# Moving splits, copies, a table load and PSUM banks between the front and the experts of a hierarchical MoE encoder layer

**Trace summary.** One profiled execution on the slowest core, in us unless ns is written; L12 is line 12 of the kernel. 1 busy time (PEld: TensorE's weight loads), 2 busy tenths in 40 slices (PEclk: granted clock), 3 DMA queues, 4 the chain that ended last, 5 costly groups with the idle time before them and its releaser, 6 DMA issues.

```text
span 1366.5 us, 19228 instructions
## 1 busy us (share of the span) xinstructions
PE 1260.3 (92%) x7198; PEld 1032.7 (76%) x7199; DVE 708.9 (52%) x896; ACT 632.9 (46%) x856; POOL 351.5 (26%) x295
## 2 busy tenths in 40 slices
PE   5999899999999999899999998599999999999970
PEld 4888767788879888767788877477788878778860
DVE  4233367321566333367321566677746575874556
ACT  4232466422323222476422323577645565774445
POOL 0532000000110332000000110257735554884330
PEclk9999999999999999999999998699999999999995
DMA  6842200034364222200024364479977887996326
GB/s 214 265 130 93 93 1 2 1 97 150 100 239 155 93 93 93 93 1 2 1 93 151 98 244 153 149 228 312 343 217 227 294 266 232 323 345 219 92 48 247
DMA packets 65339, 211.74 MB, mean 155 GB/s; under 512 B 14359, under 2 KB 14871, under 8 KB 64471
## 3 DMA queue, kind: packets, MB, share of 16 engines
q1 hardware_dynamic: 50492, 178.32, 38.1%
q0 software_dynamic: 12192, 24.00, 7.1%
q10 hardware_dynamic: 2592, 8.53, 1.6%
HBM read 200.13 MB, written 34.25 MB: 172 GB/s over the span
## 4 chain that ended last, share of the span: by engine, by line
PE 75%; DVE 8%; issue 5%; ACT 4%; DMA 3%; POOL 3%; SPq 0%; ACTq 0%; POOLq 0%; DVEq 0%
PE banks L702 20%; PE banks L704 20%; PE banks L703 20%; PE banks L868 2%; PE banks L832 2%; DMA moe_raw<-in_expert_w 2%; PE banks L903 2%; DVE moe_lo L1405 2%; PE banks L910 2%; PE banks L985 1%; PE banks L843 1%; POOL gated L602 1%; PE banks L736 1%; ACT moe_hi L1251 1%; PE banks L1010 1%
## 5 line engine op out<-in xcount | busy, mean ns | idle before, releaser
L1251 ACT ACTIVATE moe_hi<-moe_raw 128x2048 fp32r<-128x2048 f32 x102 | 195.1, 1917 | 54.7 <-PE banks L704 31.2
L1424 DVE TENSOR_TENSOR wlo<-raw,whi 128x2048 fp32r<-128x2048 f32 (+1 forms) x52 | 116.0, 2231 | 184.5 <-ACT whi L1094 184.5
L1405 DVE TENSOR_TENSOR moe_lo<-moe_raw,moe_hi 128x2048 fp32r<-128x2048 f32 x86 | 195.0, 2290 | 19.8 <-ACT moe_hi L1251 19.7
L702 PE MATMUL banks<-xT,whi 128*128 128x512 f32 x448 | 175.9, 393 | 0.0
L703 PE MATMUL banks<-xT,whi 128*128 128x512 f32 x448 | 175.5, 392 | 0.0
L704 PE MATMUL banks<-xT,wlo 128*128 128x512 f32 x448 | 175.4, 391 | 0.0
L602 POOL TENSOR_TENSOR gated<-gated,kqv 128x512 f32<-128x512 f32 x16 | 25.4, 1602 | 496.6 <-DVE kqv L1566 496.6
L702 PE MATMUL banks<-moe_lo,xeh 128*128 128x512 f32 x368 | 146.7, 399 | 4.9 <-DVE xel L1788 3.1
L702 PE MATMUL banks<-wlo,xT 128*128 128x256 f32 (+1 forms) x448 | 135.4, 302 | 13.2 <-DVE wlo L1424 13.2
L703 PE MATMUL banks<-moe_hi,xeh 128*128 128x512 f32 x368 | 145.0, 394 | 0.0
L704 PE MATMUL banks<-moe_hi,xel 128*128 128x512 f32 x368 | 144.9, 394 | 0.0
(11 more groups left out here) (262 smaller groups left out, 2317.9 us busy)
## 6 DMA issues: line engine op xcount, KB each, us to landing
moe_raw<-in_expert_w SPq DMA_DIRECT2D x192, 512.0 KB, 5.7
raw<-in_front_w SPq DMA_DIRECT2D x104, 512.0 KB, 4.5
toeplitz_rows<-bias_rows POOLq DMA_DIRECT2D x4, 1152.0 KB, 13.7
kqv<-in_x_turned SPq DMA_DIRECT2D x8, 512.0 KB, 8.0
pt<-in_x SPq DMA_DIRECT2D x2, 2048.0 KB, 10.1
x_rows<-pt ACTq DMA_DIRECT2D x8, 512.0 KB, 2.7
token_sums<-pt ACTq DMA_DIRECT2D x8, 512.0 KB, 3.7
sum_tile<-token_sums SPq DMA_DIRECT2D x8, 512.0 KB, 6.5
```

Of the source, the lines that this page charges most:

```text
L702: mm(dst, left[0], right[1], start=first, stop=False)
L1251: A(moe_hi[m % SPLIT_E], moe_raw[m % RAW_E], ACT.Copy).then_inc(e_hi, 1)
L1405: V.tensor_tensor(moe_lo[m % SPLIT_E], moe_raw[m % RAW_E], moe_hi[m % SPLIT_E].bitcast(F32), ALU.subtract).then_inc(lo_sem(m % ECH), 1)
L1424: V.tensor_tensor(view(lo, shape), view(raw[c % 2], shape), view(hi, shape).bitcast(F32), ALU.subtract).then_inc(w_split, 1)
```

**Timings so far.**

| what | us |
|---|---|
| time, median of 3 runs | 1366.95 (1366.62 to 1370.09) |
| profiled execution, its span | 1366.5 |
| TensorE busy | 1260.3 (92%) |
| VectorE busy | 708.9 (52%) |
| ScalarE busy | 632.9 (46%) |
| GpSimd busy | 351.5 (26%) |

**Computes.**

```python
def hierarchical_moe(x, w_rg, b_rg, w_re, b_re, w_ei, w_eo):
    t = x.reshape(b * s, d)
    p_group = jax.nn.softmax((t @ w_rg) + b_rg, axis=-1)
    top_p, top_g = lax.top_k(p_group, 1)
    group_onehot = jax.nn.one_hot(top_g[:, 0], N_GROUPS)
    group_gate = group_onehot * top_p
    inner_logits = jnp.einsum('td,gde->tge', t, w_re) + b_re
    sel_logits = jnp.einsum('tge,tg->te', inner_logits, group_onehot)
    top_l, top_e = lax.top_k(sel_logits, TOP_K_INNER)
    top_w = jax.nn.softmax(top_l, axis=-1)
    inner_gate = jnp.einsum('tk,tke->te', top_w, jax.nn.one_hot(top_e, EXPERTS_PER_GROUP))
    gate = (group_gate[:, :, None] * inner_gate[:, None, :]).reshape(b * s, N_EXPERTS)
    for e in range(N_EXPERTS):
        a, u = jnp.split(t @ w_ei[e], 2, axis=-1)
        y = y + gate[:, e:e + 1] * ((jax.nn.silu(a) * u) @ w_eo[e])
```

**Patch.** GpSimd makes the low parts of weight chunks 2, 3 and 4 before it waits for the slot table; VectorE made these and chunk 5 behind the routing, and now makes only chunk 5. ScalarE makes the high parts of chunks 4 and 5 ahead of the weighted one-hots, not behind the slot tables. ScalarE's copies of the last x1 tile (`keep_x1`) stand ahead of its split of chunk 1. The load of the Silu table thereby directly follows the issue of the slot tables. The second half of the first expert's rows is transposed into banks 6 and 7, without a wait for the first half's low parts. TensorE does six more matmuls of 512 columns between the token table and the gates' table; their result is not used.

```diff
@@ gpsimd
             assert steps[0] == 36
 
 
+            pool.wait_ge(e_lo, lo_by(0, 1))
+            for c in range(2, XCH + 1):
+                pool.wait_ge(e_hi, c + 1)
+                nc.gpsimd.tensor_tensor(moe_lo[c], moe_raw[c % RAW_E], moe_hi[c].bitcast(F32), ALU.subtract) \
+                    .then_inc(lo_sem(c), 1)
             pool.wait_ge(const_in, CONSTS)
             pool.wait_ge(table_ready, 1)
             nc.gpsimd.memset(wait_bearer, 0).then_inc(bearer_ready, 1)
@@ tensor
             for a in range(2):
+                if a == 1:
+                    for n in range(6):
+                        mm(bank[0][:, :], hot_token[:, 0], hot_col[:, 4 * (n % 4):4 * (n % 4) + 4], start=True, stop=True)
                 for n in range(2 * NT):
...
-            def turn_rows(b, z, gathers, part):
+            def turn_rows(b, z, gathers, part, banks=(2, 3)):
 
                 pe.wait_ge(rows_in[b], gathers * 32)
                 for g in (2 * part, 2 * part + 1):
-                    tb = bank[2 + g % 2]
-                    pe.wait_ge(xe_lo, z * 4 + g + 1)
+                    tb = bank[banks[g % 2]]
+                    if banks == (2, 3):
+                        pe.wait_ge(xe_lo, z * 4 + g + 1)
...
             turn_rows(0, 0, 1, 0)
-            turn_rows(0, 0, 1, 1)
+            turn_rows(0, 0, 1, 1, (6, 7))
@@ scalar
             e_split(0, 0)
             store_x1(SEQS - 1, 3)
+            keep_x1(SEQS - 1, 3)
             e_split(0, 1)
-            keep_x1(SEQS - 1, 3)
             e_split(0, 2)
...
-            def rows_hi(b, z, part):
+            def rows_hi(b, z, part, banks=(2, 3)):
                 for g in (2 * part, 2 * part + 1):
                     act.wait_ge(rows_T, z * 4 + g + 1 + 8)
-                    A(xe[b][0][:, g * 512:(g + 1) * 512], bank[2 + g % 2][:, :], ACT.Copy).then_inc(xe_hi, 1)
-
-            for c in range(EARLY_E, RAW_E):
+                    A(xe[b][0][:, g * 512:(g + 1) * 512], bank[banks[g % 2]][:, :], ACT.Copy).then_inc(xe_hi, 1)
+
+            for c in range(EARLY_E, SPLIT_E):
                 e_split(0, c)
...
-            for c in range(RAW_E, SPLIT_E):
-                e_split(0, c)
             A(small[:, 59:60], small[:, 58:59], ACT.Silu)
             rows_hi(0, 0, 0)
-            rows_hi(0, 0, 1)
+            rows_hi(0, 0, 1, (6, 7))
@@ vector
-            def rows_lo(b, z, part):
+            def rows_lo(b, z, part, banks=(2, 3)):
                 for g in (2 * part, 2 * part + 1):
                     dve.wait_ge(xe_hi, z * 4 + g + 1)
-                    V.tensor_tensor(xe[b][1][:, g * 512:(g + 1) * 512], bank[2 + g % 2][:, :],
+                    V.tensor_tensor(xe[b][1][:, g * 512:(g + 1) * 512], bank[banks[g % 2]][:, :],
                                     xe[b][0][:, g * 512:(g + 1) * 512].bitcast(F32), ALU.subtract).then_inc(xe_lo, 1)
 
-            for c in range(2, SPLIT_E):
-                e_split(0, c)
+            dve.wait_ge(e_lo, lo_by(0, XCH))
+            e_split(0, XCH + 1)
             rows_lo(0, 0, 0)
-            rows_lo(0, 0, 1)
+            rows_lo(0, 0, 1, (6, 7))
```

**Forecast.** One chain, from logits through VectorE's routing and the slot table to the gather, sets the length before the experts. First expert matmul 4.6 us earlier, 0.5 us from earlier copies included, and kept: 1362.3 us, range 1359.8 to 1365.0.

**Effect.** The edit hardly moved the run time (+0.39%).

The kernel became slower: 1372.59 us (median of 8 runs, 1371.25 to 1374.79) against 1367.56 us (median of 8, 1364.73 to 1370.09) for the kernel before in the same comparison. The ratio is 1.0039, with a 95% interval of 1.0029 to 1.0049.

The account below looks back on a forecast made before the run.

Parts of the forecast that it names:

- three of the low parts fall into idle time before the table: Before the slot table (866.7 us): GpSimd makes three low parts in otherwise idle time, 4.6 us each.
- the strongest way to no gain: GpSimd ends late or its lows slow routing; with the delayed gates' table 5 us given back: 1367.5 us; slower 0.05.
- GpSimd was to end near 865.3 us: Beside the routing: GpSimd's low parts end near 865.3 us, ahead of the table at 866.7 us.
- The chain from the token table to the first expert matmul: Behind the table: gather landed 875.7, ScalarE copies to 878.5, last xel about 879.3, first matmul 879.5 us, 4.6 us earlier.
- The four banks, and the splits moved ahead: Behind the gather: no waits on shared banks or late low parts; first expert matmul at 879.5, not 884.09 us.
- the earlier copies: Last x1 tile, before the routing: copies gain 1.3 us, of which 0.5 us counted, as VectorE's second low part starts later.
- the shift would be kept through the experts: Experts' first 20 us: TensorE 19.93 us busy, DMA share 0.52, so the earlier start should be kept.
- removal of VectorE's low parts behind the table: Behind the gather: VectorE made low parts until 879.8 us, delaying xel and transposes; three of them now fall before the table.
- The six added matmuls: Before the gates' table: cost about 2.6 us at half clock, raise the clock sooner; gates' path can hide in the gather.
- half clock (0.50): Between the last front matmul and first expert matmul: TensorE does little, at clock 0.50.

**Why the prediction was wrong.**

The prediction was 1362.3 us (range 1359.8 to 1365.0), faster; the kernel took 1372.59 us against 1367.56 us.

**The main cause.** GpSimd's three low parts, which the change puts beside VectorE's routing, stop it. In the changed kernel three routing operations that had taken 0.29, 0.42 and 0.17 us took 4.19, 4.63 and 2.99 us, each ending within 0.3 us of the end of a GpSimd subtraction. That is 10.9 us in sum, and the table of token numbers, for which the gather waits, came 10.5 us later. With these three low parts alone given back to VectorE, and all else of the change kept, the kernel took 1362.09 us, 0.9965 of the kernel before (0.9951 to 0.9978), where the changed kernel's ratio is 1.0039 (1.0029 to 1.0049). With the weight loads that the change brings beside the routing held back, the three operations stayed at 4.19, 4.63 and 2.99 us, so it wasn't the loads.

**The step that failed** is "three of the low parts fall into idle time before the table". It counted GpSimd's idle time and ScalarE's and took for granted that GpSimd and VectorE could work at once. The time was idle for GpSimd, but three of VectorE's routing operations could not run beside GpSimd's subtractions. The prediction did name this as the strongest way to no gain ("its lows slow the small routing operations"), but priced it, with the later gates' table, at 5 us given back in all (its 1367.5 us; 1362.3 plus 5 is 1367.3), and gave slower by over 0.3% a chance of 0.05. The stops alone measured 10.9 us.

**The step that followed from it.** GpSimd was to end near 865.3 us, and ended at 869.15 us. Its three subtractions took 13.7 us of work, as counted, but it stood idle from 854.88 to 859.98 us, waiting for a high part. ScalarE makes that part behind a small routing step of its own, which waits for VectorE, and VectorE had just been stopped for 3.9 us: the high part began at 857.99 us, not at 854.50 us as in the kernel before. So the first stop also moved the other two subtractions.

**What could have been read in the trace of before.** In the experts GpSimd's list has an addition of one column (128x1), three times for each expert. This is the timeline of the kernel before, GpSimd:

```profile
902.49 0.18 POOL L651 TENSOR_TENSOR wait_bearer<-wait_bearer 128x1 f32<-128x1 f32 x1
...
910.21 2.11 POOL L651 TENSOR_TENSOR wait_bearer<-wait_bearer 128x1 f32<-128x1 f32 x1 [6.42 <-issue]
...
922.42 4.63 POOL L663 TENSOR_TENSOR moe_lo<-moe_raw,moe_hi 128x2048 fp32r<-128x2048 f32 x1
```

and VectorE beside it:

```profile
909.98 2.28 DVE L1405 TENSOR_TENSOR moe_lo<-moe_raw,moe_hi 128x2048 fp32r<-128x2048 f32 x1
...
923.67 0.69 DVE L1814 TENSOR_TENSOR hT<-banks,hT 128x512 fp32r<-128x512 f32 x1 [1.16 <-ACT hT L1309]
925.95 1.29 DVE L1788 TENSOR_TENSOR xel<-banks,xeh 128x512 fp32r<-128x512 f32 x2 [1.59 <-ACT xeh L1270]
927.16 2.28 DVE L1405 TENSOR_TENSOR moe_lo<-moe_raw,moe_hi 128x2048 fp32r<-128x2048 f32 x1
```

The same addition takes 0.18 us where VectorE is idle and 2.11 us beside a VectorE subtraction, and it ends (912.32) 0.06 us after that subtraction (912.26). Of the 48 additions 21 took 1.3 us or more, and each of these ended within 0.1 us of the end of a VectorE subtraction; the other 27 took at most 0.79 us, and none overlaps a VectorE subtraction by more than 0.04 us. So one engine held the other up in the kernel before, only with GpSimd as the one that waited. While GpSimd subtracts (922.42 to 927.05), VectorE runs operations that read a PSUM bank, at their usual 0.69 us and 0.65 us each. Its own subtraction at 927.16 stands behind them in its list, so that start says nothing either way. The operands of the three stopped operations (`rt`, `logits`, `route_params`) all lie in SBUF, and that made it the question to ask. The Trainium skill, page "SBUF — State Buffer", section "Who interferes with whom", states it: VectorE and GpSimd have one pair of ports in common, as an exclusive lock and not as shared bandwidth; whoever issues first has it for the whole instruction, and on VectorE's side it is needed by operations with two SBUF inputs (against a GpSimd instruction that reads SBUF) or in a two-port mode. The traces here agree: two-input operations from SBUF waited up to 4.2 us and a cast 2.8 us, and reductions (0.42 us) and an operation with one input in PSUM (0.42 us) ran untouched beside the same GpSimd subtraction as the cast. Whether the cast was in a two-port mode no run here shows.

**What was right.** The chain from the token table to the first expert matmul and its terms were right. The four banks, and the splits moved ahead, were to bring the first expert matmul from 884.09 to 879.5 us; with the low parts on VectorE it came at 879.90 us. Of the earlier copies the prediction counted 0.5 us; the routing began 0.4 us earlier in the changed kernel and 0.7 us with the low parts on VectorE. In the changed kernel itself the time from landed rows to the first matmul fell from 7.92 to 5.10 us. That the shift would be kept through the experts was right as well: 4.7 us of 1366.82 us were gained by the kernel with the low parts on VectorE (1362.09 us).

**What was right but needed none of GpSimd's help.** The prediction counted the removal of VectorE's low parts behind the table as part of the gain. What delayed them before was that ScalarE made two of the high parts behind the slot tables (873.36 to 877.07 us). With those made early, VectorE did all four low parts from 867.34 to 876.23 us, hidden by the gather and the first transposes, and waited 0.43 us for the first copy of rows. Moving them to GpSimd could save almost nothing, and cost 10 us.

**Why 10.5 us of delay became 5.0 us** (medians; 4.7 us between the profiled executions). The first expert matmul came 7.6 us later, as the shorter way from rows to matmul gave back 2.8 us. The last matmul came 4.5 us later: 1.6 us came back because in the experts' first four microseconds the granted clock was 1.00 and not 0.55 (from the first matmul to the tenth 2.16 us, not 3.77 us), and some 1.3 us in TensorE's waits in the experts (11.1 us, not 12.4 us). The rest of the 3.1 us, 0.2 us, isn't traced.

**The six added matmuls and the clock.** The prediction had them cost about 2.6 us ahead of the gates' table and raise the clock sooner. Its "half clock (0.50)" for the whole stretch holds from 845 to 865 us of the kernel before; from 865 to 875 us the clock was 0.72 and from 875 to 885 us 0.62. In the kernel with the low parts on VectorE the six did raise the clock behind the token table (0.86, against 0.65 when they were taken out), and so they put off the end of the gates' table by 0.5 us, not 2.6 us. No gain or loss of theirs can be seen in the time, which was 1362.30 us without them and 1362.09 us with them, and the first expert matmuls had a granted clock of 1.00 in both. In these kernels and the changed one TensorE makes sixteen transposes in one piece ahead of the experts (3.4 to 3.5 us), in the kernel before eight, then 3.3 us of idle time, then eight. Whether that is what raises the clock of the first expert matmuls wasn't tried alone. Against it speaks the kernel with the loads held back: it too had the sixteen in one piece, after an idle time of 5.4 us (3.4 to 4.9 us in the others), and still ran its first six expert matmuls at half clock (0.43 us apart).

**What to carry to other kernels.**

Before work is put on GpSimd, look at what VectorE does in the same microseconds, and not only whether GpSimd is idle: here VectorE operations with two inputs in SBUF, and a cast, stopped until GpSimd's instruction ended, while reductions and operations that read PSUM ran on. Where VectorE was the chain, 13.7 us of GpSimd subtractions cost it 10.9 us. In the trace this shows as long busy bars of small operations, not as idle time with a releaser, so compare the length of one operation with its length elsewhere. Put such work beside VectorE's PSUM reads, or where VectorE waits. And ask first what made the work late: here two ScalarE splits, once moved, left VectorE time enough to do all of it.

**What was not expected of the hardware.**

- Not only operations with two inputs waited for GpSimd. A cast of 128x16 elements (0.17 us) took 2.99 us beside whole subtractions, and with GpSimd's work in quarters casts and scalar operations of that size with one SBUF input took 0.99 to 1.24 us.
- Cutting GpSimd's instruction into quarters left the sum as it was: 10.8 us in eleven waits against 10.9 us in three. GpSimd waits as well: one of its 1.28 us quarters took 2.33 us, and its twelve quarters took 16.2 us, where the three whole subtractions took 13.7 us.
